# Expert rows weighted as they leave PSUM, and added into x by accumulating DMAs

## The diff under test

- The weight of each slot is computed for all experts in the matmuls that already select row numbers: `hotid` has three blocks of 16 columns for each of the 8 tiles of choices (row number, high part and low part of the weight). VectorE reads the weights to `w_slot`.
- `y_out` of experts 0 to 14 is made by one operation that multiplies the PSUM rows by the slot's weight and by the gate row.
- `y_rows` is filled with zeros at the start of each layer, by four GpSimd DMAs from a zeroed tile, and no longer once from `x_in`.
- In place of `pairs_load` and `combine`, GpSimd issues eight DMAs of 512 KB that add the stored rows into x in SBUF: four for the first row of each pair, and, as each of these lands, four for the second.
- The diagonal matmuls of tile 2 are gone; `last_add` waits for both accumulating DMAs of its tile.

```diff
@@ -226,6 +226,7 @@
         pair_3 = [sb(f"pair_3{j}", [P, D], F32, A + 8192 + 8192 * j) for j in range(2)]
         hot_last = sb("hot_last", [P, NT, P], F32, A + 30720)
         slot_last = sb("slot_last", [P, NT, P], F32, A + 24576)
+        zeros = sb("zeros", [P, D], F32, A + 16384)
         cond_wide = sb("cond_wide", [P, 8, 32], F32, A)
         first_bias = sb("first_bias", [P, 4, 512], F32, A + 4096)
         first_gain = sb("first_gain", [P, 2, 512], F32, A + 12288)
...
@@ -260,7 +261,6 @@
         state = sb("state", [P, 3, DV], F32, Dr + 7168)
         y_sq = sb("y_sq", [P, DV], F32, Dr + 10240)
         h_nat = sb("h_nat", [P, 2, D], F32, Dr)
-        diag_w = sb("diag_w", [P, 2, P], F32, Dr + 8192)
         h2 = [sb(f"h2_{t}", [P, D], F32, o) for t, o in enumerate((Dr, Dr + 4096, A, A + 4096))]
         hot0 = sb("hot0", [P, NT, P], F32, A + 28672)
         sig_ret = sb("sig_ret", [P, NT, 512], F32, Dr)
...
@@ -331,7 +331,7 @@
         ovd = router_small("ovd", 32)
         slotf = small("slotf", 8)
         posk = router_small("posk", 8)
-        hotid = router_small("hotid", 128, F32R)
+        hotid = router_small("hotid", 2 * NT * 3 * NE, F32R)
         ovt = router_small("ovt", 16 * NOV)
         ovt2 = router_small("ovt2", 16 * NOV)
         ov_range_f = small("ov_range_f", 2)
...
@@ -503,16 +502,6 @@
             def x_load(t):
                 sp.dma_start(x[:, t], x_in[:, t * D:(t + 1) * D]).then_inc(x_landed[t], 16)
-
-            def pairs_load(l):
-
-                for p in range(2):
-                    sp.wait_ge(row_stored[p], (l + 1) * STORED[p])
-                for t in range(2):
-                    sp.dma_start(pair_early[t][:], y_tiles[t]).then_inc(pair_in[t], 16)
-                sp.dma_start(pair_2[:], y_tiles[2]).then_inc(pair_in[2], 16)
-                for j in range(2):
-                    sp.dma_start(pair_3[j][:], y_tiles[3][:, j]).then_inc(pair_in[3], 16)
             for piece in range(PRE - ADA_PIECES):
                 first_load(piece)
...
@@ -542,7 +529,6 @@
                     load(l * RAW + first, s, l * RAW + (first + 1 - AHEAD))
                 for r in range(RAW_MIX + AHEAD + 2 * RAW_SLOTS, RAW):
                     load(l * RAW + PRE + r, r % RAW_SLOTS, l * RAW + PRE + r + 1)
-            pairs_load(DEPTH - 1)
             for t in range(NT):
                 sp.wait_ge(norm_done, t + 1)
                 sp.dma_start(out[t * P:(t + 1) * P], x[:, t]).then_inc(out_stored, 16)
...
@@ -691,10 +677,6 @@
             def misc(l, name):
                 if name == "u":
-                    if l == 0:
-                        for t in range(NT):
-                            act.dma_start(y_tiles[t], x_in[:, t * D:(t + 1) * D].unsqueeze(1).broadcast_to([P, 2, D])
-                                          ).then_inc(y_filled, 16)
                     retention_pair(l, 0)
                     retention_pair(l, 2)
                     head_deviations(l, 0)
...
@@ -721,6 +703,8 @@
                     copy_rows(l, "q", j)
                 elif name in ("v0", "v1"):
                     which, dst = ("q", qT) if name == "v0" else ("k", kT)
+                    if name == "v0" and j == 0:
+                        act.wait_ge(y_filled, (l + 1) * 16 * NT)
                     act.wait_ge(unit_ready, unit_value(l, which, j))
                     act.activation(dst[:, :, j * P:(j + 1) * P],
                                    ps[:, 4 + (UNIT0[which] + j) % 2].rearrange("p (a b) -> p a b", a=HEADS),
...
@@ -1226,9 +1210,10 @@
                 v.tensor_tensor(wts[:, 0:4], top[:, 0:4], r1[:], ALU.mult)
                 v.tensor_tensor(wts[:, 4:8], top[:, 4:8], r1[:], ALU.mult)
-                v.tensor_tensor(hotid[:].rearrange("p (s e) -> p s e", e=NE), hots[:].rearrange("p (s e) -> p s e", e=NE),
-                                k("slotid").unsqueeze(2).broadcast_to([P, 2 * NT, NE]), ALU.mult)
-
+                hots3 = hots[:].rearrange("p (s e) -> p s e", e=NE)
+                hotid3 = hotid[:].rearrange("p (s n) -> p s n", n=3 * NE)
+                hot_w3 = rt[:].rearrange("p (s e) -> p s e", e=NE)
+                v.tensor_tensor(hotid3[:, :, 0:NE], hots3, k("slotid").unsqueeze(2).broadcast_to([P, 2 * NT, NE]), ALU.mult)
                 v.tensor_tensor(chosen_f[:], hots[:, 0:64], hots[:, 64:128], ALU.add)
                 v.wait_ge(pos_ready, l + 1)
...
@@ -1243,8 +1228,12 @@
                 lo(l, MIX, RAW_MIX)
                 for j in range(2):
                     for t in range(NT):
-                        one = v.tensor_scalar(hot[:, j, t], k("iota"), posk[:, 4 * j + t:4 * j + t + 1], None, ALU.is_equal)
-                one.then_inc(hot_ready, 1)
+                        v.tensor_scalar(hot[:, j, t], k("iota"), posk[:, 4 * j + t:4 * j + t + 1], None, ALU.is_equal)
+                slot_weights = wts[:].unsqueeze(2).broadcast_to([P, 2 * NT, NE])
+                v.tensor_tensor(hotid3[:, :, NE:2 * NE], hots3, slot_weights, ALU.mult)
+                v.tensor_tensor(hot_w3, hots3, slot_weights, ALU.mult)
+                v.drain()
+                v.tensor_tensor(hotid3[:, :, 2 * NE:3 * NE], hot_w3, hotid3[:, :, NE:2 * NE], ALU.subtract).then_inc(hot_ready, 1)
                 pair_weights()
                 gathered_lo(l * NE, 0, [0])
                 lo(l, MIX + 1, RAW_MIX + 1)
...
@@ -1253,7 +1242,9 @@
                 for q in range(2, W_SLOTS):
                     lo(l, MIX + q, RAW_MIX + q)
                 v.wait_ge(idx_sum, l + 1)
-                v.tensor_scalar(idx[:], ps[:, 6, 496:512], -1.0, None, ALU.add).then_inc(idx_ready, 1)
+                v.tensor_scalar(idx[:], ps[:, 6, 464:480], -1.0, None, ALU.add).then_inc(idx_ready, 1)
+                v.tensor_reduce(w_slot[:], ps[:, 6, 480:512].rearrange("p (h e) -> p e h", h=2), AX, ALU.add)
+                v.drain()
             def pair_weights():
...
@@ -1271,8 +1261,6 @@
                     at_last = NE * t + NE - 1
                     one = v.tensor_scalar(hot_last[:, t], k("iota"), pos[:, at_last:at_last + 1], w_last[:, t:t + 1],
                                           ALU.is_equal, ALU.mult)
-                for j in range(2):
-                    one = v.tensor_scalar(diag_w[:, j], ident, w_early[:, 4 * j + 2:4 * j + 3], None, ALU.mult)
                 one.then_inc(hot_last_ready, 1)
             def overflow_count():
...
@@ -1361,7 +1349,11 @@
                         v.wait_ge(w_used, l * PROD + (MIX + EXP * before + EXP + W_SLOTS))
                         v.wait_ge(row_stored[before % 2], l * STORED[before % 2] + (before // 2) * 16 + 32)
                     cols = slice(512 * half, 512 * half + 512)
-                    one = v.tensor_tensor(y_out[:, before % 2, cols], ps[:, 2 + half], gate_row[:, cols], ALU.mult)
+                    if before == NE - 1:
+                        one = v.tensor_tensor(y_out[:, before % 2, cols], ps[:, 2 + half], gate_row[:, cols], ALU.mult)
+                    else:
+                        one = v.scalar_tensor_tensor(y_out[:, before % 2, cols], ps[:, 2 + half], w_slot[:, before:before + 1],
+                                                     gate_row[:, cols], ALU.mult, ALU.mult)
                     if half == 1:
                         one.then_inc(y_copied, 1)
                     elif before == NE - 1:
...
@@ -1404,22 +1396,12 @@
                     v.scalar_tensor_tensor(x[:, t], pair(t, j), weights[:, 4 * j + t:4 * j + t + 1], x[:, t], ALU.mult, ALU.add)
                     v.drain()
-            def combine(l, t, complete=False):
-
-                v.wait_ge(pair_in[t], (l + 1) * PAIR_DMAS[t])
-                weighted_pair(t, w_early)
-                if complete:
-                    v.sem_inc(x_final, 1)
-
-            def last_add(l, t, complete=True):
-
+            def last_add(l, t):
+
+                v.wait_ge(pair_in[t], (l + 1) * 32)
                 v.wait_ge(last_added, l * NT + (t + 1))
-                one = v.tensor_tensor(x[:, t].rearrange("p (h n) -> p h n", h=2), ps[:, ADD_BANK[t]:ADD_BANK[t] + 2],
-                                      x[:, t].rearrange("p (h n) -> p h n", h=2), ALU.add)
-                if complete:
-                    one.then_inc(x_final, 1)
-                else:
-                    v.drain()
+                v.tensor_tensor(x[:, t].rearrange("p (h n) -> p h n", h=2), ps[:, ADD_BANK[t]:ADD_BANK[t] + 2],
+                                x[:, t].rearrange("p (h n) -> p h n", h=2), ALU.add).then_inc(x_final, 1)
             def normed_output(t):
...
@@ -1450,11 +1432,9 @@
                     v.drain()
                     v.sem_inc(x_final, NT)
                 else:
-                    combine(l - 1, 0)
                     last_add(l - 1, 0)
-                    last_add(l - 1, 1, False)
+                    last_add(l - 1, 1)
                     norm_tile(l, 0, "h1", 0)
-                    combine(l - 1, 1, True)
                     lo(l, 0, RAW_OF_W[0])
                     norm_lo(l, "h1", 0)
```

(54 more changed lines are left out.)

## The computation

```python
def rmsnorm(x, g):
    y = x * lax.rsqrt(jnp.mean(x * x, axis=-1, keepdims=True) + EPS)
    return y * g

def moe(h, w_router, b_router, w_gate, w_up, w_down):      # h: 512 tokens x 1024
    expert_idx, weights = route(hf, w_router, b_router)    # 2 of 16 experts for each token
    ...                                                    # rows gathered by expert
    def expert_block(args):
        xblk, e = args
        return (jax.nn.silu(xblk @ w_gate[e]) * (xblk @ w_up[e])) @ w_down[e]
    yb = lax.map(expert_block, (xb, block_e))
    y_slots = yb.reshape(n_slots, d) * slot_w[:, None]
    return jax.ops.segment_sum(y_slots, slot_tok, num_segments=t)

for l in range(2):
    h = modulate(rmsnorm(x, norm1_g[l]), sh1, sc1)
    x = x + g1 * mixer(h, ...)
    h = modulate(rmsnorm(x, norm2_g[l]), sh2, sc2)
    x = x + g2 * moe(h, ...)
return rmsnorm(x, final_g)
```

## Baseline

| | |
|---|---|
| median of three runs | 1518.17 us |
| span of the profiled execution | 1518.4 us |
| PE busy | 1473.5 us (97%) |
| DVE (VectorE) busy | 1123.9 us (74%) |
| ACT (ScalarE) busy | 771.8 us (51%) |
| POOL (GpSimd) busy | 115.5 us (8%) |
| PE's share of the chain that ended last | 81% |
| DVE's share of that chain | 11% |

### Profiler output for the unedited kernel

The page is one execution under the profiler, slowest core; times in us unless marked ns, Lnnn a source line. Parts: engine busy times, 40 slices in busy tenths (PEclk is TensorE's granted clock), DMA queues, the critical chain, the costliest instruction groups (busy, mean ns, idle before and its releaser), DMA issues.

```text
span 1518.4 us, 19000 instructions
## 1 busy us (share of the span) xinstructions
PE 1473.5 (97%) x6934; PEld 1171.4 (77%) x6934; DVE 1123.9 (74%) x1513; ACT 771.8 (51%) x1102; POOL 115.5 (8%) x139
## 2 busy tenths in 40 slices
PE   6999999999999999999989999999999999999996
PEld 1778888788878777788758888778888787877874
DVE  4584567564668999999987656754345799999998
ACT  3333423322255777777733343241233477777773
POOL 0000000000001111110000000100000111111100
PEclk9999999999999999999999999999999999999999
DMA  9565465464556999999966543542244779999995
GB/s 378 218 200 194 161 194 188 146 194 158 204 191 238 363 368 381 368 382 366 347 250 196 189 139 110 186 135 96 85 166 153 268 281 367 375 377 379 371 366 224
DMA packets 107334, 377.80 MB, mean 249 GB/s; under 512 B 16505, under 2 KB 16697, under 8 KB 106468
## 3 DMA queue, kind: packets, MB, share of 16 engines
q1 hardware_dynamic: 90720, 331.39, 60.5%
q0 software_dynamic: 15264, 40.92, 7.5%
q10 hardware_dynamic: 1252, 4.22, 0.8%
HBM read 361.62 MB, written 34.64 MB: 261 GB/s over the span
## 4 chain that ended last, share of the span: by engine, by line
PE 81%; DVE 11%; ACT 3%; issue 2%; DMA 2%; DVEq 1%; ACTq 0%; SPq 0%; POOLq 0%
PE ps L1564 24%; PE ps L1566 23%; PE ps L1565 23%; DVE w_lo L1343 5%; ACT w_hi L754 2%; PE ps L1653 2%; PE ps L1821 2%; DVE y_out L1364 1%; DMA raw<-w 1%; PE ps L1716 1%; PE ps L1774 1%; PE ps L1720 1%; PE ps L1761 1%; PE ps L1868 1%; DMA rope<-rotary 0%
## 5 line engine op out<-in xcount | busy, mean ns | idle before, releaser
L1343 DVE TENSOR_TENSOR w_lo<-raw,w_hi 128x1024 fp32r<-128x1024 f32 x360 | 426.5, 1219 | 14.2 <-ACT w_hi L754 14.0
L754 ACT ACTIVATE w_hi<-raw 128x1024 fp32r<-128x1024 f32 x360 | 367.5, 1057 | 27.2 <-PE ps L1566 26.9
L904 DVE TENSOR_TENSOR w_lo<-raw,w_hi 128x1024 fp32r<-128x1024 f32 x136 | 166.1, 1224 | 231.7 <-ACT w_hi L583 230.3
L583 ACT ACTIVATE w_hi<-raw 128x1024 fp32r<-128x1024 f32 x136 | 143.0, 1057 | 341.3 <-PE ps L1566 339.6
L1564 PE MATMUL ps<-w_hi,hT_lo 128*128 128x512 f32 x576 | 232.0, 403 | 3.8 <-DVE hT_lo L985 3.8
L1566 PE MATMUL ps<-w_hi,hT_hi 128*128 128x512 f32 x576 | 226.5, 393 | 0.0
L1565 PE MATMUL ps<-w_lo,hT_hi 128*128 128x512 f32 x576 | 226.3, 393 | 0.0
L1564 PE MATMUL ps<-w_hi,xgT_lo 128*128 128x512 f32 x512 | 206.7, 404 | 4.3 <-DVE w_lo L904 1.0
L1566 PE MATMUL ps<-w_hi,xgT_hi 128*128 128x512 f32 x512 | 200.5, 392 | 0.0
L1565 PE MATMUL ps<-w_lo,xgT_hi 128*128 128x512 f32 x512 | 200.1, 391 | 0.0
L1564 PEld LDWEIGHTS ps<-w_hi,hT_lo 128*128 128x128 f32 x576 | 109.3, 190 | 29.7 <-DVE hT_lo L985 4.8
(11 more groups left out here) (259 smaller groups left out, 2060.2 us busy)
## 6 DMA issues: line engine op xcount, KB each, us to landing
raw<-w SPq DMA_DIRECT2D x592, 512.0 KB, 5.5
h_rows<-h POOLq DMA_DIRECT2D x8, 1024.0 KB, 5.4
ahead<-w SPq DMA_DIRECT2D x4, 2048.0 KB, 10.8
x_state<-x POOLq DMA_DIRECT2D x2, 2048.0 KB, 7.5
y_rows<-x_in ACTq DMA_DIRECT2D x4, 1024.0 KB, 12.4
x<-x_state POOLq DMA_DIRECT2D x4, 1024.0 KB, 6.8
pair_early<-y_rows SPq DMA_DIRECT2D x4, 1024.0 KB, 7.0
x<-x_in SPq DMA_DIRECT2D x4, 512.0 KB, 11.5
```

The costliest lines, as they stand in the source:

```text
L583: act.activation(w_hi[:, q % W_SLOTS], raw[:, r % RAW_SLOTS], ACT.Copy).then_inc(w_hi_ready, 1)
L754: act.activation(w_hi[:, n % W_SLOTS], expert_piece(e, n), ACT.Copy).then_inc(w_hi_ready, 1)
L904: v.tensor_tensor(w_lo[:, q % W_SLOTS], raw[:, r % RAW_SLOTS], w_hi[:, q % W_SLOTS], ALU.subtract).then_inc(raw_used, 1)
L1343: v.tensor_tensor(w_lo[:, n % W_SLOTS], expert_piece(e, n), w_hi[:, n % W_SLOTS], ALU.subtract).then_inc(raw_used, 1)
```

## Measured

The kernel now needs 1.4% more time.

The changed kernel takes 1539.95 us (median of four runs, 1536.23 to 1541.73) where the kernel before takes 1517.8 us in the same comparison: a ratio of 1.014, with a 95% interval of 1.0127 to 1.0153. It is 1.4% slower, some 22 us. The prediction was 1520.5 us with a range up to 1534.

The account below looks back on a forecast made before the run. TensorE was taken to bound the expert stages, VectorE's work the layer ends. Middle end +3 us, tail -1.5 and second multiply about +1 summed to +2.5 us, giving 1520.5 us, range 1507 to 1534.

Parts of the forecast that it names:

- the middle end: End of the first layer: first norm starts some 8 us late, about 5 us comes back, net +3 us.
- The doubled transfer: Additions at both layer ends: an accumulate nearly doubles transfer time, some 23 us for all eight, tile 1's second after about 18.
- The start at 750.4 us: Middle end: the first four accumulating DMAs go out at about 750.4 us, where the plain loads went out.
- Some 5 us of removed work coming back behind the first norm: Middle end: about 5 us of VectorE work removed behind the first norm comes back, against its 8 us late start.
- A gain of 1.5 us at the tail: End of the second layer: last tile lands near 1510 us, its remaining work ends near 1517 us, net -1.5 us.
- One microsecond for the second multiply: Expert stages: copying rows out with a second multiply adds at most 0.2 us per expert, perhaps 1 us surfacing in all.
- The way to the other side, 1508 us if adding ran near plain speed: Both ends: all eight additions land within 16 us, each end gains 5 to 6 us; faster by over 0.2%: chance 0.36.

## Afterwards

### Why the prediction was wrong

The forecast leaned to the right side, slower, but put the likeliest time at 1520.5 us and the upper end of its range at 1534, and the kernel took 1539.95. It had the price of an addition right. It failed on when the additions start, on what the removed work gives back, and on what waits behind the additions in GpSimd's queue. In the spans of the two traces the middle end cost 12.0 us where 3 were forecast, the tail 5.6 where a gain of 1.5 was, and all the rest 4.0 where 1 was.

**The main cause.** The DMAs that add into x take twice the DMA engines' time of plain loads, and VectorE has to wait for them at both layer ends: 14.6 us at the middle end (the end of the first layer) and 7.6 us at the tail (the end of the second). With the same eight DMAs per layer as plain copies, same queue and waits (their rows left out of x), the kernel took 1522.9 us; with the old loads and VectorE's adds put back and the rest of the change kept, it took 1521.5 us (kernel before, beside both: 1519.2). At the end of the first layer the additions landed one per 2.5 us for 512 KB, the plain copies one per 1.25 us. In the additions' stretch the 16 engines are never idle and carry 207 GB/s; with the old pair loads and the weight loads beside them they carried 383. The windows of the changed kernel, then of the kernel before (busy us of PE, PEld, DVE, ACT, POOL, then PEclk, DMA share, GB/s):

```profile
768.00:782.00 14.00, 0.28 (x1) 0.00 (x0) 4.64 (x5) 2.39 (x4) 2.54 (x3) 0.65 1.04 207
```

```profile
751.00:762.00 11.00, 9.99 (x42) 6.82 (x41) 9.83 (x16) 5.71 (x9) 0.00 (x0) 1.00 0.98 383
```

The Trainium skill, page "Collectives: The Full Stack", section "The bandwidth ceiling: the fold count and why AG ≠ RS ≠ AR", says of reductions between cores that the add in the DMA engine is not what costs: "it's slower because the add needs **two source reads**", and so runs at about half of a copy. By that rule an addition into x reads both the stored row and x, and this case's traces agree with the factor of two for a transfer within one core: 2.5 against 1.25 us. They show the time and not the reads.

**The doubled transfer: right.** The prediction took an accumulate as nearly twice a plain transfer, tile 1's second landing 18 us after the first issue. At the tail VectorE could use it 19.2 us after (1503.27 to 1522.44). At the middle end, beside the next layer's weights, it took 21.5 us (756.90 to 778.43), where the prediction had 22. The estimate held at both ends.

**The start at 750.4 us: wrong, the first of three misses.** The prediction let the additions go out where the old loads went out. They went out at 756.9, 6.5 us later: 1.1 us because the store of expert 14's rows, for which they wait, was itself issued later, 4.8 us because that store took 9.2 us to land and not 4.4, and 0.6 us from its landing to the first addition. The issue rows of that store, changed kernel and kernel before (us to landing):

```profile
y_rows<-y_out,idx POOLq DMA_INDIRECT x1, 9.2
```

```profile
y_rows<-y_out,idx POOLq DMA_INDIRECT x1, 4.4
```

In the old kernel the SyncE queue waited for that store before it loaded pairs and, behind them, the next layer's weights: it issued nothing from 744.4 to 750.4 us. Removing the pair loads also removed this wait, and the weights then ran beside the store. With the next layer's weight loads held back until the store had landed, it landed in 6.2 us and the additions went out at 754.2, so the weights account for 3.0 of the 4.8 us. With the old loads back it took 5.9 us, so some 1.5 us come with the rest of the change; their cause stays open. Holding the weights gained nothing (1542.0 us), as they then ran beside the additions, one of which now took 3.8 us. Mostly by the late start, the first norm came 13.8 us late, not 8.

**Some 5 us of removed work coming back behind the first norm: wrong.** The lag behind the old kernel went from 13.8 us at the first norm to 13.1 where TensorE works without a gap again, so 0.7 us came back. The removed work was not what the old kernel waited for there. VectorE's multiply-adds behind the first norm, in the kernel before:

```profile
768.52 2.64 DVE L1404 SCALAR_TENSOR_TENSOR x<-pair_early,w_early,x 128x1024 f32<-128x1024 f32 x2
...
783.89 2.64 DVE L1404 SCALAR_TENSOR_TENSOR x<-pair,w_early,x 128x1024 f32<-128x1024 f32 x2
```

The first two ran while TensorE still added the last expert's rows and turned (transposed) tile 0. The other two ran while it worked on tile 1, and it waited 0.7 us behind them. TensorE's own start lagged by 12.0 us only, since it had been at those last rows until 770.5 us. But it had now been idle for 14.2 us and came back at half its clock. TensorE's timeline of the kernel before and of the changed kernel, then its wait and the chain of the changed kernel:

```profile
770.47 1.04 PE L1653 MATMUL ps<-const,h_nat 128*128 128x128 f32 x8
```

```profile
782.49 1.94 PE L1629 MATMUL ps<-const,h_nat 128*128 128x128 f32 x8 [14.21 <-issue]
```

```profile
PE ps L1629 <- DVE h_nat L958: 3.1, 1, 3.1
```

```profile
795.50 0.43 PE ps L1540
...
799.66 0.23 PE ps L1541
```

Turning tile 0 took 1.94 us and not 1.04. After the next pause, of 3.1 us, nine matmuls of tile 1 took 0.43 us each (the 1.2 GHz level; before, three did) and then 0.23 us again (2.4 GHz), which is 1.2 us more of TensorE's time. With this the lag grew from 12.0 us at tile 0's turning to 13.1 at tile 2's.

**A gain of 1.5 us at the tail: wrong in sign.** The tail grew by 5.6 us. The step that was left out is GpSimd's order: the row of the final norm (`final_g`) was loaded by the same engine behind the additions. It went out at 1519.3 instead of 1484.2 us, and VectorE waited 4.9 us for it. With the row issued ahead of the additions the kernel took 1535.9 us, 4.1 us less, and its tail was 1.2 us longer than before rather than 5.6. So 4.4 us of the miss are this order; even without it the tail gained nothing, as VectorE still waited 8.3 us for the first tile's rows. The Trainium skill, page "DMA: Bandwidth & Descriptors", section "SWDGE vs HWDGE vs iDMA", has accumulating DMAs issued from GpSimd alone; no run here tried another engine, but it would explain why the additions had to join this queue.

**One microsecond for the second multiply: not contradicted, and not shown.** With the old loads and adds back, the weights and the zero fill in all cost 2.3 us, and no run divides this. The experts of the first layer came out 1.1 us late in the changed kernel and 0.6 us late with the pair loads back, but 0.9 us early with the plain copies, which have the same second multiply: differences of this size are not the multiply's own. Another 1.6 us arose in the second layer's router stage (14.8 us from the last store of h to the first gather, against 13.2 before). It is there too with the final norm's row issued first, but with the weights held back, with the plain copies and with the pair loads back that stage took 13.2 us. So it is neither the weights' nor the additions' own cost, and its cause stays open.

**The way to the other side, 1508 us if adding ran near plain speed: wrong too.** The plain copies gave 1522.9 us, not 1508. Even at plain speed VectorE waits 9.4 us at the middle end, which fits the late start and the two dependent rounds (no run separated them), and 2.9 us at the tail for the final norm's row. On this evidence faster additions alone would not have made the change pay.

### What to carry to other kernels

Here a DMA that adds took the DMA engines twice the time of a plain one (2.5 against 1.25 us for 512 KB): price it so, and use it only where those engines have idle time before the sum is needed. Work taken off VectorE gave next to nothing where TensorE was the one waited for (0.7 of some 5 us), and a wait that goes away with a transfer may have been what kept a later stream off the DMA engines. When DMAs that wait for each other move to an in-order engine, list all that stood behind them there: each of those is late as well.

### What the runs showed that was not expected

- DMA engines busy for the whole stretch carried 383 GB/s of plain loads (of pairs and weights), 207 GB/s of additions and 274 GB/s of additions and weight loads together; the rate alone, without the share, would look like spare bandwidth.
- GpSimd spent 0.84 us on issuing one addition of 512 KB and 0.53 us on issuing one plain copy of the same shape.
- After 14.2 us without work TensorE turned tile 0 at the lower clock level (granted clock 0.50 from 782.5 to 786 us) and reached full speed at about 789 us. After a pause of 3.1 us it was at the lower level again (0.50 from 795.5 to 799.3 us), and only then stayed at 1.00, 17 us after it had work again.
